# Memory values from split weights and a split operand, a regrouped operand, and two more load slots

## The edit

The memory values become three split products, as the keys are: `mv` joins `SPLIT_BLOCKS`, and the f32 products and `mem_whole` go. The memory operand is laid out in four groups of four row blocks, each group first its high, then its low half, so that one load writes a line of 4 KB a partition instead of four of 1 KB. The whole operand stays in place until the values are done, so its slots at 32 and 40 KB come back to the loads then and no longer after the keys. The slots at 0 KB (until the end of block i) and at 8 KB (until the end of pb) also take early loads, and the load of the core's own rows of x, which lies at 8 KB, follows that. The steps of the cross attention's softmax are planned a little later.

```diff
@@ -116,7 +116,7 @@
-SPLIT_BLOCKS = ("f", "i", "kv", "mk")
+SPLIT_BLOCKS = ("f", "i", "kv", "mk", "mv")
 SPLITS = [p for p in range(NP) if PIECES[p][1][0] in SPLIT_BLOCKS]
...
 HI_KB = (128, 132)
@@ -146,7 +146,7 @@
-MEM_LANDS, MEM_HALF_KB = 20, MEM_KB + KT
+MEM_LANDS = 20
 MEM_OPENS, MEM_CLOSES = END["pa", 3], END["mv", 0]
...
 ACT_BEFORE = ACT_OP_KB + FF - (MEM_SLOTS_KB[0] + SLOT) - 1
@@ -154,7 +154,7 @@
     _used = {}
-    for _kb in ALWAYS_KB + SCAN_KB + KEYS_KB + WINDOW_KB + MEM_SLOTS_KB + (HIGH_SLOT_KB, MERGED_KB, GATES_KB):
+    for _kb in ALWAYS_KB + SCAN_KB + KEYS_KB + WINDOW_KB + MEM_SLOTS_KB + (HIGH_SLOT_KB, MERGED_KB, GATES_KB, OWN_ROWS_KB):
         _last = [LAST_PIECE[x] for x in range(_n) if PLACE[x] == _kb]
...
             _last.append(END["i", 1] + SCAN_OUT_BEHIND)
@@ -165,16 +165,21 @@
                 _last.append(END["i", 1] if _kb == HIGH_SLOT_KB else window_done(_kb + SLOT))
-            elif _kb >= MEM_HALF_KB and LAST_PIECE[_n] > END["mk", 0]:
-                _last.append(END["mk", 0])
             elif LAST_PIECE[_n] > MEM_CLOSES and not (_kb == 24 or _kb == 16 and LAST_PIECE[_n] > END["fu", ACT_BEFORE]):
...
         elif _kb == MERGED_KB:
-            if LAST_PIECE[_n] <= MEM_CLOSES:
+            if LAST_PIECE[_n] <= END["i", 1]:
+                _last.append(window_done(_kb + SLOT))
+            elif LAST_PIECE[_n] > MEM_CLOSES:
+                _last.append(max(END["wo", 3], END["mk", 0] + 4))
+            else:
                 continue
-            _last.append(max(END["wo", 3], END["mk", 0] + 4))
+        elif _kb == OWN_ROWS_KB:
+            if LAST_PIECE[_n] > END["pb", 3]:
+                continue
+            _last.append(window_done(_kb + SLOT))
         elif _kb == GATES_KB:
...
         _used[_kb] = max(_last, default=-1)
@@ -185,10 +190,10 @@
 MEM_FREE = {kb: max(LAST_PIECE[n] for n, x in enumerate(PLACE) if x == kb and LAST_PIECE[n] <= MEM_OPENS) for kb in MEM_SLOTS_KB + (HIGH_SLOT_KB,)}
+OWN_ROWS_FREE = max(LAST_PIECE[n] for n, x in enumerate(PLACE) if x == OWN_ROWS_KB)
 for _p in (FIRST["mk", 0], FIRST["mk", 0] + 1):
...
-MEM_PLACE_FROM = min(n for n, kb in enumerate(PLACE) if kb in (32, 40) and LAST_PIECE[n] > END["mk", 0])
 KEYS_PLACE_FROM = min(n for n, kb in enumerate(PLACE) if kb in KEYS_KB)
@@ -235,7 +240,7 @@
 for _, _b, _, _m, _ in PIECES:
-    PE_TIME.append((PE_TIME or [0])[-1] + _m * {"f": 3 * TT, "i": 3 * TT, "kv": 3, "mk": 3 * MT, "mv": 3.8 * MT}.get(_b[0], 1.9))
+    PE_TIME.append((PE_TIME or [0])[-1] + _m * {"f": 3 * TT, "i": 3 * TT, "kv": 3, "mk": 3 * MT, "mv": 3 * MT}.get(_b[0], 1.9))
 STEP_TIME = 7.8
@@ -316,18 +321,17 @@
     e = END["mk", 0]
-    for i in range(4):
-        at(e + 1 + i, ("mem_whole", i))
     at(e + 1, ("keys_kept",))
...
     at(e + 1, ("x_turned",))
-    at(e + 2, ("x_scores",), ("x_max",), ("x_probs",))
-    at(e + 4, ("x_probs_turned",))
+    at(e + 2, ("x_scores",), ("x_max",), act=1)
+    at(e + 4, ("x_probs",))
+    at(e + 5, ("x_probs_turned",))
     at(e + 8, ("mem_values_kept",), ("x_out",))
...
     at(END["xo", 3] + EVAC + 6, ("root", "x2"))
-    at(FIRST["pb", 0] + 1, ("x_own_load",))
+    at(OWN_ROWS_FREE + 1, ("x_own_load",))
     for c in range(4):
...
     for c in range(FF):
@@ -425,9 +429,8 @@
         x_own = at("x_own", OWN_ROWS_KB, [P, D])
-        mem_hl = at("mem_hl", MEM_KB, [P, KT, 2, M], F32R)
-        mem_op = at("mem_op", MEM_KB, [P, KT, M])
-        mem_raw = at("mem_raw", MEM_KB, [P, KT, 2, M])[:, :, 1, :]
+        mem_hl = at("mem_hl", MEM_KB, [P, KT // 4, 2, 4, M], F32R)
+        mem_raw = at("mem_raw", MEM_KB, [P, KT // 4, 2, 4, M])[:, :, 1]
         mem_squared = at("mem_squared", 4, [P, PK * M])
...
         hx = at("hx", 176, [P, KT, OWN])
@@ -509,9 +512,6 @@
                         sp.wait_ge(piece_done, PLACE_FREE[n] + 1)
-                    if n == MEM_PLACE_FROM:
-
-                        sp.wait_ge(S("mem_whole"), KT)
                     if n == KEYS_PLACE_FROM:
...
                         sp.wait_ge(S("state_sum"), 2)
@@ -559,7 +559,7 @@
                     elif name in ("mk", "mv"):
-                        pe.wait_ge(S("mem_split" if name == "mk" else "mem_whole"), k + m)
+                        pe.wait_ge(S("mem_split"), k + m)
                     elif name == "xo":
...
                     else:
@@ -587,9 +587,9 @@
                     name = b[0]
-                    if name == "mk":
-                        return [(t, [mem_hl[:, k, 0, t * P:(t + 1) * P], mem_hl[:, k, 1, t * P:(t + 1) * P]],
-                                 [mem_hl[:, k, 0, t * P:(t + 1) * P]]) for t in range(MT)]
+                    if name in ("mk", "mv"):
+                        return [((0 if name == "mk" else 2) + t, [mem_hl[:, k // 4, x, k % 4, t * P:(t + 1) * P] for x in range(2)],
+                                 [mem_hl[:, k // 4, 0, k % 4, t * P:(t + 1) * P]]) for t in range(MT)]
                     if name in ("f", "i", "kv"):
...
                         return [(BANK[b] if name == "kv" else t, [hl[:, k, t, 0], hl[:, k, t, 1]], [hl[:, k, t, 0]]) for t in tiles]
@@ -611,13 +611,6 @@
                         pe.wait_ge(sem, count)
-                        if b[0] == "mv":
-                            for k in range(k0, k0 + m):
-                                for t in range(MT):
-                                    last = pe.matmul(bank[2 + t], mem_op[:, k, t * P:(t + 1) * P], raw[n][:, col + (k - k0) * N:col + (k - k0 + 1) * N],
-                                                     start=k == 0, stop=k == KT - 1)
-                            last.then_inc(piece_done, 1)
-                            return
                         for k in range(k0, k0 + m):
...
                             f = slice(col + (k - k0) * N, col + (k - k0 + 1) * N)
@@ -856,12 +849,11 @@
                     act.wait_ge(piece_done, MEM_FREE[MEM_SLOTS_KB[j]] + 1)
-                    rows = slice(2 * j * PK, 2 * (j + 1) * PK)
-                    act.dma_start(mem_raw[:, rows], a["mem"][:, rows]).then_inc(S(f"mem_in{j}"), 16)
+                    act.dma_start(mem_raw[:, j], a["mem"][:, 4 * j:4 * (j + 1)]).then_inc(S(f"mem_in{j}"), 16)
...
-                    act.wait_ge(piece_done, window_done(OWN_ROWS_KB + SLOT) + 1)
+                    act.wait_ge(piece_done, OWN_ROWS_FREE + 1)
                     act.dma_start(x_own[lower, :], a["x_own"]).then_inc(S("x_own_in"), 16)
@@ -1007,9 +999,9 @@
                         act.wait_ge(operand_ready, TURN["oa", 1] + 1)
-                    act.activation(mem_squared[:, :].rearrange("p (k n) -> p k n", k=PK), mem_raw[:, i * PK:(i + 1) * PK], ACT.Square).then_inc(S("mem_squared"), 1)
+                    act.activation(mem_squared[:, :].rearrange("p (k n) -> p k n", k=PK), mem_raw[:, i // 2, i % 2 * PK:(i % 2 + 1) * PK], ACT.Square).then_inc(S("mem_squared"), 1)
                     for k in range(i * PK, (i + 1) * PK):
-                        act.activation(mem_hl[:, k, 0, :], mem_raw[:, k, :], ACT.Copy, scale=gains[:, 3 * KT + k:3 * KT + k + 1]).then_inc(S("mem_hi"), 1)
+                        act.activation(mem_hl[:, k // 4, 0, k % 4, :], mem_raw[:, k // 4, k % 4, :], ACT.Copy, scale=gains[:, 3 * KT + k:3 * KT + k + 1]).then_inc(S("mem_hi"), 1)
...
                     act.wait_ge(piece_done, END["mk", 0] + 1)
@@ -1148,7 +1140,7 @@
                         dve.wait_ge(S("mem_hi"), k + 1)
-                        dve.scalar_tensor_tensor(mem_hl[:, k, 1, :], mem_raw[:, k, :], gains[:, 3 * KT + k:3 * KT + k + 1], mem_hl[:, k, 0, :].bitcast(F32),
+                        dve.scalar_tensor_tensor(mem_hl[:, k // 4, 1, k % 4, :], mem_raw[:, k // 4, k % 4, :], gains[:, 3 * KT + k:3 * KT + k + 1], mem_hl[:, k // 4, 0, k % 4, :].bitcast(F32),
                                                  ALU.mult, ALU.subtract).then_inc(S("mem_split"), 1)
...
                         dve.wait_ge(S("mem_added"), X_PARTS)
@@ -1424,14 +1416,6 @@
-                def mem_whole(i):
-
-                    if i == 0:
-                        dve.wait_ge(piece_done, END["mk", 0] + 1)
-                    for k in range(4 * i, 4 * i + 4):
-                        dve.tensor_tensor(mem_op[:, k, :], mem_hl[:, k, 0, :].bitcast(F32), mem_hl[:, k, 1, :].bitcast(F32), ALU.add).then_inc(S("mem_whole"), 1)
-                        dve.wait_ge(S("mem_whole"), k + 1)
-
                 def mem_values_kept():
...
                     dve.tensor_scalar(vx[:, 1], bank[3], rstd_mem(1), None, ALU.mult).then_inc(S("vx_kept_too"), 1)
```

More of the change, by code:

```diff
@@ L1448, in _ @@
                          "sw_probs_turned": sw_probs_turned, "scan_gate": scan_gate, "turn": turned_, "evac": evac, "gated": gated,
-                         "mem_part": mem_part, "x_max": x_max, "x_probs": x_probs, "mem_values_kept": mem_values_kept, "mem_whole": mem_whole, "finish": finish}
+                         "mem_part": mem_part, "x_max": x_max, "x_probs": x_probs, "mem_values_kept": mem_values_kept, "finish": finish}
                 for q in SPLIT_BEHIND[-1]:
```

## The program it belongs to

```python
h = rmsnorm(x, norm_mix)
q_a, f_a, i_a, g_a, q_b, k_b, v_b, gate_a, gate_b = split(h @ w_in)
o_a = hgrn2_mixer(q_a, f_a, i_a, g_a, lb, norm_g)      # gated linear recurrence
o_b = swa_mixer(q_b, k_b, v_b, positions, sinks)        # sliding-window attention
merged = sigmoid(gate_a) * (o_a @ w_proj_a) + sigmoid(gate_b) * (o_b @ w_proj_b)
x = x + merged @ w_out
hx, mem_n = rmsnorm(x, norm_x), rmsnorm(mem, norm_mem)
q, k, v = hx @ wq_x, mem_n @ wk_x, mem_n @ wv_x         # mem: 256 tokens x 2048, wk_x, wv_x: 2048 x 512
p = softmax(q @ k.T / sqrt(128))                        # 4 heads of 128
x = x + (p @ v) @ wo_x
hf = rmsnorm(x, norm_ffn)
x = x + (silu(hf @ w_gate) * (hf @ w_up)) @ w_down      # d_ff 5632
out = rmsnorm(x, norm_final)
```

## Baseline

| what | before |
|---|---|
| median of 3 runs | 899.4 us (898.92 to 902.95) |
| the profiled execution | 896.62 us |
| its span, slowest core (core 4) | 895.1 us |
| spans of the 8 cores | 883.9 to 895.1 us |
| TensorE busy | 763.4 us (85%) |
| VectorE / ScalarE busy | 255.4 us (29%) / 193.7 us (22%) |
| moved by DMA | 278.16 MB, mean 311 GB/s |
| chain that ended last: TensorE / DMA / SyncE's queue | 55% / 22% / 16% |

### One profiled run, no edit

The page is one execution under the profiler, slowest core; times in us unless marked ns, Lnnn a source line. Parts: engine busy times, 40 slices in busy tenths (PEclk is TensorE's granted clock), DMA queues, the critical chain, the costliest instruction groups (busy, mean ns, idle before and its releaser), DMA issues.

```text
span 895.1 us, 10266 instructions; the slowest of 8 cores (883.9 to 895.1 us)
## 1 busy us (share of the span) xinstructions
PE 763.4 (85%) x3376; PEld 377.3 (42%) x3376; DVE 255.4 (29%) x414; ACT 193.7 (22%) x295; POOL 0.2 (0%) x4
## 2 busy tenths in 40 slices
PE   8899999999999999967999999999666666666663
PEld 7766665565666764322545432333112111111110
DVE  4846221635345402404533132121111111000001
ACT  4754222522233112104421121111000000000001
POOL 0000000000000000000000000000000000000000
PEclk9999999999999999876888889999999999999998
DMA  8988788977889999999999979999999999999993
GB/s 264 339 292 283 262 261 270 320 244 239 283 259 313 334 336 348 299 337 331 345 344 328 334 241 330 346 345 339 336 346 347 334 340 341 345 333 339 344 342 120
DMA packets 42018, 278.16 MB, mean 311 GB/s; under 512 B 5169, under 2 KB 7665, under 8 KB 9137
## 3 DMA queue, kind: packets, MB, share of 16 engines
q1 hardware_dynamic: 39632, 274.85, 91.9%
q10 hardware_dynamic: 2338, 2.66, 1.1%
HBM read 276.97 MB, written 0.52 MB: 310 GB/s over the span
## 4 chain that ended last, share of the span: by engine, by line
PE 55%; DMA 22%; SPq 16%; ACT 2%; issue 2%; DVE 2%; DVEq 0%; ACTq 0%
PE psum L624 23%; PE psum L636 22%; SPq L529 16%; DMA raw<-in_w_gate 8%; DMA raw<-in_w_down 8%; DMA mem_raw<-in_mem 5%; PE psum L617 4%; DMA x_raw<-in_x_win 2%; PE psum L672 1%; PE psum L682 1%; PE psum L705 1%; ACT high L846 1%; PE psum L771 0%; PE psum L778 0%; PE psum L754 0%
## 5 line engine op out<-in xcount | busy, mean ns | idle before, releaser
L624 PE MATMUL psum<-raw,hx 128*64 128x512 f32 x736 | 172.3, 604 | 42.3 <-DMA raw<-in_w_up 23.8
L636 PE MATMUL psum<-high,hl 128*128 128x512 f32 x544 | 134.3, 398 | 5.0 <-ACT high L846 4.8
L624 PE MATMUL psum<-raw,act_op 128*64 128x512 f32 x352 | 85.5, 602 | 49.6 <-DMA raw<-in_w_down 49.6
L636 PEld LDWEIGHTS psum<-high,hl 128*128 128x128 f32 x544 | 101.4, 190 | 35.6 <-issue 15.1
L994 ACT ACTIVATE part<-psum 64x512 f32<-64x512 f32 x57 | 33.7, 592 | 374.5 <-PE psum L624 369.7
L624 PEld LDWEIGHTS psum<-raw,hx 128*64 128x64 f32 x736 | 51.1, 137 | 150.6 <-issue 149.7
L624 PE MATMUL psum<-raw,own_op 128*64 128x512 f32 x448 | 102.4, 597 | 0.0
L1088 DVE TENSOR_TENSOR low<-raw,high 128x1024 fp32r<-128x1024 f32 x48 | 58.3, 1224 | 46.4 <-ACT high L846 44.5
L624 PEld LDWEIGHTS psum<-raw,act_op 128*64 128x64 f32 x352 | 25.0, 136 | 109.2 <-issue 109.1
L636 PE MATMUL psum<-low,hl 128*128 128x512 f32 x272 | 68.4, 390 | 0.3 <-DVE low L1088 0.3
L846 ACT ACTIVATE high<-raw 128x1024 fp32r<-128x1024 f32 x48 | 50.1, 1051 | 51.9 <-PE psum L636 43.2
(11 more groups left out here) (216 smaller groups left out, 517.7 us busy)
## 6 DMA issues: line engine op xcount, KB each, us to landing
raw<-in_w_in SPq DMA_DIRECT2D x75, 1024.0 KB, 11.8
raw<-in_w_gate SPq DMA_DIRECT2D x44, 1024.0 KB, 29.7
raw<-in_w_up SPq DMA_DIRECT2D x44, 1024.0 KB, 32.1
raw<-in_w_down SPq DMA_DIRECT2D x44, 1024.0 KB, 33.6
raw<-in_w_out SPq DMA_DIRECT2D x16, 1024.0 KB, 30.3
raw<-in_w_proj_b SPq DMA_DIRECT2D x8, 1024.0 KB, 16.1
raw<-in_w_proj_a SPq DMA_DIRECT2D x8, 1024.0 KB, 15.3
x_raw<-in_x_win SPq DMA_DIRECT2D x8, 512.0 KB, 15.5
```

The lines of the kernel that those rows point to most:

```text
L624: last = pe.matmul(bank[BANK[b]][rows, :], own_operand(b, k), raw[n][:, f], start=k < 2, stop=k >= rows_of(b) - 2)
L636: last = pe.matmul(bank[o], stat_op, w, start=p == FIRST[b] and half == 0 and k == 0 and i == 0, stop=p == END[b] and half == 1 and k == k ...
```

## Measured

The edit saved 0.85% of the run time.

| what | before | after |
|---|---|---|
| median of 6 runs each, same comparison | 899.16 us (897.69 to 902.95) | 892.45 us (lowest 891.38) |
| ratio after/before, 95% interval | | 0.9915 (0.9892 to 0.9937) |
| span of the profiled execution, slowest core | 895.1 us | 890.7 us |
| spans of the 8 cores | 883.9 to 895.1 us | 885.8 to 890.7 us |
| mean of the 8 spans | 889.5 us | 889.1 us |

Two of the six executions after, of 939.80 and 942.58 us, had cores at a mean granted clock of 0.88 to 0.92, and the ratio leaves them out. The kernel became faster by 0.85%. The table shows something odd at once: in the two profiles the slowest core gained 4.4 us, the mean core almost nothing (the two need not be of one chip).

What follows compares the result with a forecast made beforehand. The prediction took the weight stream to bound the kernel from 280 us on. Idle DMA removed (6.7 us), small packets (1 to 3) and early slots (2 to 4) summed to 10 to 13 us, about 12 kept: 887 us, from 877 to 899.

Steps and rivals of the forecast that it cites:

- The weight stream sets the pace, and TensorE time counts only through the slots: From 280 us on, weight loading limits; saved TensorE time counts only where it prevents DMA idling or opens slots sooner.
- the 6 us forecast: Memory values' products on TensorE: 64 f32 products take 34.4 us, 96 split ones about 28, saving 6 us.
- The stall goes and TensorE leaves the values about 20 us earlier: Before the output projection: 4 KB lines land the memory load sooner, removing most of a 15.4 us stall.
- the rival that was named as the strongest way to a slower time: Slow memory load or new splits delaying softmax keep the stall; late slots idle DMA 6 us more; about 905 us; slower: 0.08.
- 6.7 us of idle DMA go: Around the memory values, DMA idles 6.7 us for want of free slots; nearly all of it should go.
- Two slots come back later at a cost of 6 us of lead, outweighed: Slots at 32 and 40 KB return later, costing 2 MB or 6 us of lead; TensorE's 20 us outweigh it.
- The small packets slow the stream, 1 to 3 us: During the memory load, small packets lower the rate to 317 GB/s for 19 us; worth 1 to 3 us with neighbouring time.
- The lead of the early slots, 2 to 4 us: From 240 to 280 us, two early slots let 2 MB start while DMA idles 0.13 of its time: 2 to 4 us.
- The sum, 12 us: Whole kernel: the gains add to 10 to 13 us, of which about 12 were kept.

## Review

### Why the prediction was right in the main, and where it was wrong

**Main cause of the measured outcome.** The changed kernel takes 892.45 us against 899.16 (ratio 0.9915) because TensorE no longer waits 14 to 22 us for m_op, the operand of the output projection. Its last copies stood in VectorE's program behind the first memory part, a step that waits for the load of the memory operand. On cores whose granted clock was 0.81 from 363 us on, that wait made TensorE come so late to the memory values that no slot was free and the DMA idled 7 to 9 us; these cores ended last in the profile (889.4 to 895.1 us, the others 883.9 to 887.8) and set the time. After, the DMA share there is 0.99 or more on all cores, and all end within 885.8 to 890.7 us. It shows in parts: with the memory operand's regrouping alone, which removes the wait, the time falls by 0.79% and cores at the lower clock end 7.3 us sooner. With the two early slots alone it falls by 1.18%, also without the wait. Where the early slots were opened but the memory parts were held at their old places, the wait was back at 15 to 22 us. The cores there that kept full clock up to 280 us and fell to 0.81 later ended at 893 to 896 us, as such cores do before.

**The weight stream sets the pace, and TensorE time counts only through the slots: right.** The values' products became cheaper by the 6 us forecast (34.4 to about 28 us), and this moved nothing: regrouped operand alone 889.38 us, with the split values added 888.66, intervals nearly the same.

**The stall goes and TensorE leaves the values about 20 us earlier: right (25.7 us), but for a reason that was only half of it.** The prediction said that the stall goes because lines of 4 KB let the memory load land sooner. They do (37.8 to 12.2 us), and they suffice alone. But in the whole change they aren't needed for it: with 1 KB lines put back it took 886.33 us, ratio 0.9885. This step failed: it took the plan's order as fixed. The early slots shift which tile lies in which slot, and with it the first memory parts from pieces 183 and 185 of the weights to 197 and 199, behind the last steps that make m_op, at 184 and 188. With one constant of the plan changed so that the parts stand there, and nothing else, no core waited for m_op, and the DMA idled no more on the cores at 0.81 (share 1.00). Hence the rival that was named as the strongest way to a slower time, the memory load staying slow, would not have brought the stall back: in the run with 1 KB lines no core waited for m_op, and TensorE waited at most 10.7 us for the memory operand itself.

**6.7 us of idle DMA go: right in size, not seen as a matter of some cores.** The prediction read it from one core, the slowest, which is one of the four that idled (6.7 to 8.7 us). Cores at full clock had none to lose. With the regrouped lines alone they end 1.7 us sooner on average (885.2 against 886.9 us), the lower-clock ones 7.3 us. With only the memory parts planned later, on another chip, they end no sooner (885.6 against 885.2 us), while two cores at the lower clock end at 886.1 and 887.8 us, where such cores of the kernel before end at 893.7 on average.

**Two slots come back later at a cost of 6 us of lead, outweighed: right.** No DMA share below 0.99 is left between 482 and 545 us.

**The small packets slow the stream, 1 to 3 us: not shown either way.** From 363 to 382 us alone the rate is 318 GB/s with 4 KB lines, at a clock of 0.81, and it was 317 before. Over all of the load, from 300 to 440 us, of the four partial changes run on one chip the two with 4 KB lines moved 338 GB/s on average over their cores and the two with 1 KB lines 334, at a DMA share of 1.00. That is worth 1.7 us (an estimate). But the two with 1 KB lines also had the early slots, so which of the two lowers the rate is open. What the lines did is decide when the load landed.

The Trainium skill, page "DMA: Bandwidth & Descriptors", section "Queues, rings and completion order", says that a DMA engine goes round the queues that it has work for and drains one packet, a bundle of descriptors, at each turn. The landing times fit this: what the profile counts as packets, about one for each line, fell on ScalarE's queue from 2338 to 802, and the landing from 37.8 to 12.2 us with the weights' queue full beside it. No run here shows the turns themselves.

**The lead of the early slots, 2 to 4 us: right in size where the stall is gone (about 4 us at the lower clock, 2 to 3 at the full one), and nothing on lower-clock cores where it isn't.** The prediction added it as an independent term. On such cores it is not independent: with the stall kept, the DMA idled 10.4 to 11.2 us instead of 6.7 to 8.7.

**The sum, 12 us, was about twice what came (6.7 us).** In a later comparison, on one chip, the early slots alone, and the change without the regrouped operand, gained 10.6 and 10.5 us, so the terms can add up to nearly the forecast. What the sum takes as given is the rate of the stream. In the first profile of the changed kernel it was 335 to 337 GB/s on all cores from 545 to 700 us at a share of 1.00, against 339 to 343 in that of before. The same changed kernel streamed at 338 to 341 GB/s in two later profiles, so the lower rate isn't the change's own doing. If 336 instead of 340 GB/s held from 280 to 860 us, that is some 7 us (an estimate). The cores agree: those at a mean clock of 0.965 or more ended at 888.5 us on average in the comparison (24 cores), and at 881.5 us (14 cores) on the two chips of these later profiles, near the 882.2 us of the early slots alone. So the whole change seems to gain there what its parts do, though only single cores show it and no whole execution. How much of the missing 5 us the rate explains stays open, as the kernel before may have been slowed too in that comparison (899.16 us, against 896.81 on the chip of the parts); so does what sets the rate.

The Trainium skill, page "HBM Reference", section "Specifications (TRN2)", puts the share of a core at about 358 GB/s when both cores of a pair stream. The rows here from 545 to 700 us, 335 to 343 GB/s at a DMA share of 1.00 with all eight cores streaming, lie 4 to 6% below it, so the measured rates stand here; no run here has one core of a pair streaming alone.

### What to carry to other kernels

Read every core before summing idle time: here only the cores at the lower clock had idle DMA engines around the values, and they set the time. When an engine waits on a load in program order, ask first whether the waiting step can stand later; one constant of the plan removed the wait as a new layout did. When a plan derives positions from slot use, a change of slots moves steps that the diff doesn't mention, so compare the order of instructions on each engine, not only the diff.

### What the runs showed that was not expected

The same kernel at a DMA share of 1.00 streamed at 335 to 337 GB/s in one profile and at 338 to 341 in two others. A stall of 21 us on TensorE cost cores at full clock 2 us at most, and their DMA share stayed at 0.99 or more through it. While TensorE stalled, its granted clock fell from 0.81 or 1.00 to 0.50 (400 to 405 us), and from 410 to 415 us, when it was busy again, it was still 0.50 to 0.67. And 2 MB of lead was worth about 4 us or nothing on lower-clock cores, depending on a wait 100 us later.
